# Low parts of the weight units: all made on VectorE, none on POOL, in an eight-core hybrid decoder step

## The edit

The list `ON_POOL` becomes false for all 88 units. Before, it was true for 22: units 37 and 47 (one key unit each of heads 2 and 3), unit 50 (zx,0), unit 60 (qx,0), and in the tail 62 to 70, 72, 73, 75, 76, 78, 80, 82, 84 and 86. Their low parts are made by VectorE in `split_low`, at the start of the same job whose preparation they belonged to, in the same form and with the same signal. POOL keeps the x tiles, the memory tokens, the small copies and the power. Nothing else is changed: the loads, their order, ScalarE's part and the products are the same.

```diff
-    units, on_pool, turn = [], [], 0
+    units, on_pool = [], []
     for j, todo in enumerate(prep):
         for n, item in enumerate(todo):
             if item[0] == "w":
                 todo[n] = item + (len(units),)
                 units.append(item[1])
-                in_prefix = any(job[0] == "pre" for job in jobs[j - 3:j + 1]) and any(job[0] == "pre" for job in jobs[j + 1:j + 6])
-                pool = not in_prefix and (turn % 2 == 1 or jobs.index(("scores", H - 1)) < j < jobs.index(("out", 3, 0)))
-                if j < jobs.index(("state", 0)):
-                    pool = False
-                elif item[1][0] == "kv":
-                    pool = item[1][2] == 1
-                elif item[1] in (("mv", 1), ("mv", 3)):
-                    pool = False
-                on_pool.append(pool)
-                turn += not in_prefix
+                on_pool.append(False)
```

## The program it belongs to

```python
xn = rms_norm(x, g_norm)
proj = xn @ w_in              # 1024 x 8200: q k v o z (mLSTM), gates, b c x s (conv), qx zx (attention)
h  = mlstm_chunkwise(q, k, v, gates, C0, n0, m0)      # 4 heads x 256, matrix memory, running max
y_ml = rms_norm(sigmoid(o) * h, g_head) * silu(z_ml)
y_cv = b_g * (conv_b + conv3(c_g * xc)) * silu(z_cv)  # width 512
mk, mv = split(rms_norm(mem, g_mem) @ w_mem_kv)       # 256 memory tokens
y_xa = softmax(qx @ mk.T / sqrt(128)) @ mv * silu(z_x)   # 4 heads x 128
y = x + concat(y_ml, y_cv, y_xa) @ w_out              # 2048 x 1024
y = rms_norm(y, g_final)
```

## Baseline

| | us |
|---|---|
| runs of the kernel before | 740.74, 741.94, 788.38 (median 741.94) |
| the profiled execution, its own time | 742.76 |
| its span (first to last instruction, slowest core, core 4) | 741.0 |
| spans of the 8 cores | 734.5 to 741.0 |
| TensorE busy, core 4 | 717.6 (97%) |
| VectorE / ScalarE / POOL busy, core 4 | 382.1 / 309.1 / 183.2 |

### Profiler output for the unedited kernel

How to read it: one execution, slowest core, us unless ns; L and a number is a source line. 1 busy time by engine, 2 the same in 40 slices (tenths; PEclk the granted TensorE clock), 3 DMA queues, 4 the chain that set the end, 5 groups by cost and what they waited for, 6 DMA issues and landing times.

```text
span 741.0 us, 13212 instructions; the slowest of 8 cores (734.5 to 741.0 us)
## 1 busy us (share of the span) xinstructions
PE 717.6 (97%) x4777; PEld 660.5 (89%) x4777; DVE 382.1 (52%) x668; ACT 309.1 (42%) x581; POOL 183.2 (25%) x104
## 2 busy tenths in 40 slices
PE   9899999999999999999999999999999998988995
PEld 7899999999988888898888889889888998877994
DVE  4576645677654544536454353644644245653333
ACT  4444534566343234235323524532342254464441
POOL 2423211100222222043222202522220046333230
PEclk9999999999999999999999999999999999999898
DMA  8423313266814124353412436522240633445341
GB/s 242 120 98 142 121 52 132 87 192 191 193 58 140 32 88 106 83 188 114 143 29 88 107 108 208 182 68 105 86 79 7 178 119 88 145 138 159 126 142 58
DMA packets 27519, 87.86 MB, mean 119 GB/s; under 512 B 3380, under 2 KB 5952, under 8 KB 27328
## 3 DMA queue, kind: packets, MB, share of 16 engines
q1 hardware_dynamic: 27008, 86.98, 39.4%
q10 hardware_dynamic: 448, 0.04, 0.0%
HBM read 82.75 MB, written 4.26 MB: 117 GB/s over the span
## 4 chain that ended last, share of the span: by engine, by line
PE 91%; ACT 2%; DMA 2%; DVE 2%; issue 1%; POOL 1%; SPq 0%; DVEq 0%; ACTq 0%; POOLq 0%
PE bank L605 29%; PE bank L607 28%; PE bank L606 28%; DMA xraw<-x_pre 2%; PE bank L822 1%; POOL stl L565 1%; PE bank L806 1%; PE bank L812 1%; PE bank L660 0%; PE bank L636 0%; ACT sth L922 0%; PE bank L827 0%; PE bank L790 0%; PE bank L883 0%; PE bank L600 0%
## 5 line engine op out<-in xcount | busy, mean ns | idle before, releaser
L605 PE MATMUL bank<-kvh,xth 128*128 128x512 f32 (+2 forms) x560 | 197.3, 352 | 2.9 <-DVE xtl L1178 2.6
L607 PE MATMUL bank<-kvh,xtl 128*128 128x512 f32 (+2 forms) x560 | 195.0, 348 | 0.0
L606 PE MATMUL bank<-kvl,xth 128*128 128x512 f32 (+2 forms) x560 | 195.0, 348 | 0.0
L548 POOL TENSOR_TENSOR xraw<-xraw,cols 128x1024 f32<-128x1024 f32 x56 | 115.0, 2057 | 289.1 <-DMA xraw<-x_pre 223.1
L605 PEld LDWEIGHTS bank<-kvh,xth 128*128 128x128 f32 x560 | 106.0, 189 | 16.3 <-issue 4.1
L607 PEld LDWEIGHTS bank<-kvh,xtl 128*128 128x128 f32 x560 | 106.0, 189 | 13.8
L606 PEld LDWEIGHTS bank<-kvl,xth 128*128 128x128 f32 x560 | 106.1, 189 | 12.1
L605 PE MATMUL bank<-xnh,sth 128*128 128x264 f32 (+1 forms) x384 | 112.0, 292 | 1.8 <-POOL stl L565 1.8
L607 PE MATMUL bank<-xnh,stl 128*128 128x264 f32 (+1 forms) x384 | 110.3, 287 | 0.0
L606 PE MATMUL bank<-xnl,sth 128*128 128x264 f32 (+1 forms) x384 | 110.0, 286 | 0.0
L1178 DVE TENSOR_TENSOR xtl<-xraw,xth 128x1024 fp32r<-128x1024 f32 x56 | 73.1, 1305 | 42.5 <-ACT xth L934 40.8
(11 more groups left out here) (353 smaller groups left out, 1259.6 us busy)
## 6 DMA issues: line engine op xcount, KB each, us to landing
raw<-w_all SPq DMA_DIRECT2D x87, 512.0 KB, 4.8
xraw<-x_pre SPq DMA_DIRECT2D x56, 512.0 KB, 4.5
bcs<-row_home SPq DMA_DIRECT2D x4, 396.0 KB, 8.5
xo<-x_own SPq DMA_DIRECT2D x2, 532.0 KB, 9.8
xres<-x_own SPq DMA_DIRECT2D x1, 1056.0 KB, 8.6
y_out<-rs SPq DMA_DIRECT2D x4, 264.0 KB, 2.3
c<-C_start SPq DMA_DIRECT2D x4, 258.0 KB, 6.4
C_own_out<-Cf SPq DMA_DIRECT2D x4, 258.0 KB, 3.7
```

What stands on the lines that cost most here:

```text
L548: pool.tensor_tensor(r, r, gmain.unsqueeze(2).broadcast_to([P, KD, P]), ALU.mult).then_inc(S["x_scaled"], 1)
L605: pe.matmul(out, lhs[0], rhs[0], start=first, stop=False, skip_group_check=True)
L606: pe.matmul(out, lhs[0], rhs[1], start=False, stop=False, skip_group_check=True)
L607: return pe.matmul(out, lhs[1], rhs[0], start=False, stop=last, skip_group_check=True)
```

## On the chip

The kernel needs nearly the same time, 0.43% more.

The changed kernel takes 744.15 us (median of 6), the kernel before 740.97 on the same chip: a ratio of **1.0043, interval 1.0028 to 1.0058**, some 3.2 us slower. In some executions of either kernel one die runs at a lower clock (788.38 and 805.96 us here); ratios and intervals leave these out, the medians given do not. The forecast was 744.2, within 2%, as 2.3 us over 741.94.

What follows compares the result with a forecast made beforehand. TensorE, busy 97% of the span, bounds the kernel, so only its standstills or slow stretches count. -0.6 (unit 63) + 2.9 (units 69, 70, 73, 76) = +2.3 us over 741.94 gives 744.2, range 739.5 to 749.5.

Steps and rivals of the forecast that it cites:

- 110 to 590 us, and the output stretch: Stretches where TensorE never stops: low parts moved to VectorE there were forecast to cost 0.
- the eleven units costed at nothing: Units 37, 47, 50, 60, 72, 75, 78, 80, 82, 84 and 86: each forecast at cost 0.
- Unit 63: Low part of qx,2: TensorE's wait ends at 620.4 us, held by qx,1's bank; gain 0.6, bounds 0 and 1.8.
- Units 66 to 68: Low parts around `gated`: new VectorE work and 2.0 us returned in L1452 hide each other; 0, bounds -1 and +0.7.
- The named danger: mk,1 waiting for unit 66's low part: cover about half a microsecond, cost up to 0.7 if gone.
- The four places: Units 69, 70, 73, 76: low part ahead of the item VectorE wants; 0.6, 0.9, 0.7, 0.7, sum 2.9, bounds 0 and 4.9.
- The sum of standstills: Whole kernel: -0.6 for unit 63 and +2.9 for units 69, 70, 73, 76 give +2.3 us.
- The clock: Slow TensorE clock after standstills in the tail: not in the forecast sum, only a rival's extra of 3.4 to 5.2 us.
- Rival C: Tail: longer standstills bring more slow clock, 3.4 to 5.2 us on top, 748 to 749.5; chance 0.14 within 2%, 0.03 beyond.
- the forecast case: The prediction's own outcome, 744.2 us, +2.3 over 741.94; chance 0.60.
- Rival A: POOL's share was a brake: blocking, unit 63's wait and the slow clock after it go; -3.6, 738.3; chance 0.11.
- Two per cent: 14.8 us, taken as about what a measurement of this kernel can tell from no change.

Runs made afterwards that it cites:

- free_ones: The kernel before, with only the low parts of units 37, 47, 50, 60, 72, 75, 78, 80, 82, 84 and 86 on VectorE: ratio 1.002.
- only_63: The kernel before, with the low part of unit 63 alone on VectorE: ratio 1.0048.
- sixtytwo_68: The kernel before, with only the low parts of units 62 to 68 on VectorE: ratio 0.9991.
- the filled pair: The changed kernel and the kernel before, each with TensorE computing products of ones in place of standing still: 740.21 and 738.61 us.
- before_filled: The kernel before, with TensorE computing products of ones in place of standing still: 738.61 us, ratio 0.9952 to the kernel before.
- four_later: The changed kernel, with the low parts of units 69, 70, 73 and 76 later in VectorE's order: ratio 1.0011 to the kernel before.
- four_vector: The kernel before, with the low parts of units 69, 70, 73 and 76 alone moved to VectorE: 746.83 us, ratio 1.0074.
- four_twice: The changed kernel, with the low parts of units 69, 70, 73 and 76 made twice on VectorE: 754.89 us, ratio 1.0166 to the kernel before.
- later_67_pool: The changed kernel, with units 69, 70, 73 and 76 later in VectorE's order and unit 67 back on POOL: ratio 1.0025 to the kernel before.

## Afterwards

### Why the prediction was right, and where not

- **110 to 590 us, and the output stretch, cost 0**: right in the changed kernel; TensorE is busy for 479.89 of 480 us and for 20 of 20. But the eleven units costed at nothing were worth about 1.5 us when moved alone (free_ones). 0.3 of it is found, in `mx` behind POOL's unit 69; in the changed kernel that part can't arise, as unit 69 is not on POOL. The rest stays unexplained.
- **Unit 63, gain 0.6**: right in size and reason. The wait fell from 1.8 to 1.3 us, for the bank of qx,1, and TensorE starts qx,2 by 0.56 us sooner. (That the first step of the table also falls by 0.5, 19.49 to 18.96 at full clock, is chance: it is the sum of three.) It left out the condition that POOL has no other low part at that time, which only_63 showed.
- **Units 66 to 68, taken as 0, with bounds -1 and +0.7**: this step failed. The prediction saw that L1452 got 2.0 us back and set it off against 2.4 of new low parts on VectorE. But the chain does not run through these low parts: it runs from the end of `gated` to ScalarE's squares, to its high part of unit 68, to `kth` of mk,1, and to VectorE's second `ktl`. Unit 67's low part stands where VectorE would be idle; unit 66's does delay `gated` by 1.2, but on a VectorE that is itself 1.7 earlier there. The step was worth -1.4 us (5.87 to 4.45), and -0.6 with full clock (5.04 to 4.45), where POOL's instruction met the other product. TensorE shows the same 0.6: up to mk,0 it gains 1.16 at full clock (17.51 to 16.35), 0.56 of it unit 63's, the rest the bank that it no longer waits for. Another -0.3 lies in the next step, where POOL's unit 68 had held up `mx` (5.91 to 5.63 in sixtytwo_68), and which the prediction did not see at all. The named danger did come, but small: the low part of unit 66 ends at 633.78 + 1.23 = 635.01 on core 6, and TensorE's first product of mk,1 starts at 635.26, 0.26 us after the last of mk,0, where within a unit the distance is 0.12. So mk,1 waited for its low part by some 0.14 us.
- **The four places, +2.9**: right in place, reason and order. Against a kernel that has nothing on POOL beside these steps either, they cost 0.6 (6.23 against 5.64), 0.86 (5.44 against 4.58), 0.65 and 0.65, with -0.05 to the fourth `ktl`: 2.7. The kernel before did not have these 5.64 and 4.58, as POOL's units 68 and 69 held up `mx` there by 0.28 and 0.2; so from before to after the table shows only +2.2 (0.3 + 0.65 - 0.05 + 0.65 + 0.65 against 0.6 + 0.9 + 0 + 0.7 + 0.7).
- **The sum of standstills, +2.3**: it was +0.8 by TensorE's busy time on the mean of the cores (9.8 to 10.6 us), 0.8 to 1.1 by the steps at full clock. What was left out is one thing in several places, the time for which POOL's subtractions held up VectorE: at `den`, in `gated` and at `mx`, twice.
- **The clock, kept out of the sum** and given to rival C as an extra: this was the second failure. Of 3.2 us measured, 0.8 to 1.6 are standstill (the filled pair); the other 1.6 to 2.4 are put down to the clock, as what is left. The slow clock left the stretch from 620 to 640 on all cores, and it came to that from 640 to 660 on seven of eight. Rival C's mechanism was at work inside the forecast case, with 1.6 to 2.4 us instead of its 3.4 to 5.2.
- **Rival A** (a brake goes, faster) was half right: the block beside `gated` was on the path, and its removal, with that at `mx`, is a gain of 1.1 to 1.9 us that the forecast had at 0. It is outweighed by the four places. The slow clock from 620 to 640, which it wanted back as 1.8 us, had cost 1.2 up to the second `ktl` (the first two steps are 25.71 us in the kernel before, 24.53 in before_filled).
- **Two per cent as what a measurement can tell** was far too wide: the interval of the ratio is 0.3% wide.

So the sum of +2.3 had 0.7 to 1.5 us too much standstill in it, and 1.6 to 2.4 us of clock were missing from it. The two errors nearly cancel, and the kernel before ran at 740.97 beside the changed one and not at the 741.94 that the sum started from, which took off another 1. That the time came out to 0.1 us is luck. What was right by its mechanism is the sign, the four places and unit 63.

### What to carry to other kernels

When work moves to an engine that walks a fixed order, its load says little: look at each place for what it then waits on and what stands behind it. A waiting step ahead of an item that the bottleneck wants cost half of its length or more at each of four places here (0.6 to 0.9 of 1.2 us); the same instructions a few jobs later cost 0.4 us in all. Moving one of two neighbouring instructions can make both engines collide where they did not before (only_63). When an instruction gets shorter, follow the chain from its end over the other engines before calling the return hidden. And where the bottleneck is TensorE, price each standstill twice, once as time and once as clock. A gain of 1 us of standstill was not to be seen in the time of eight cores (four_later, sixtytwo_68) until the clock was held up.

### What the runs showed of the hardware

- A standstill of TensorE costs more than its length. four_vector: 1.5 us more standstill, 5.5 us more time. four_twice: 4.9 us more standstill than the changed kernel, 9.1 us more time. Up to 29 products of ones in the idle time brought the granted clock from 0.93 to 0.99 up to 1.00 on all cores, and 3.6 to 4.9 us. Which core falls to the lower of the two levels, and where, differs between cores of one run with the same standstills (before: all eight cores stand still for 9.8 or 9.9 us, with 0.94 to 0.99). One slow stretch lengthens a step by about 1.5 us (18.95 to 20.46 in the first step of sixtytwo_68, 9.76 to 11.25 at unit 73 in four_later).
- A VectorE subtraction with both inputs in SBUF took 3.39 us instead of 1.22 beside a POOL subtraction (only_63), a product 2.90 instead of 0.70 (later_67_pool) and 2.72 instead of 0.71 (before); POOL's took 3.48 instead of 2.40. A VectorE step on three numbers per partition with one input (`mx`) took 0.44 and, in free_ones, 0.69 us instead of 0.17, and ended with POOL's subtraction.
